# Rotary embedding of k and q moved from GpSimd to VectorE in a sparse-attention decoder step

### What does this kernel compute?

```python
def rope(x, pos):
    ...
    x1, x2 = xf[..., :half], xf[..., half:]
    return jnp.concatenate([x1 * cos - x2 * sin, x2 * cos + x1 * sin], axis=-1).astype(x.dtype)

def odd_mixer(h, past_k, past_v, past_kidx, w_in, w_out):
    ...
    q, k, v, qi, ki, wi = jnp.split(proj, [s1, s2, s3, s4, s5], axis=-1)
    q = rope(q.reshape(n, t, H_C, HEAD_DIM), pos_q)
    k = rope(k.reshape(n, t, KV_C, HEAD_DIM), pos_q)
    qi = rope(qi.reshape(n, t, H_IDX, D_IDX), pos_q)
    ki = rope(ki[:, :, None, :], pos_q)[:, :, 0]
    ...
    o = dsa_attention(q, k_all, v_all, qi, ki_all, wi * (H_IDX ** -0.5), pos_q, pos_k)
    return jnp.einsum('nte,ed->ntd', o.reshape(n, t, H_C * HEAD_DIM), w_out), k, v, ki

def dsa_attention(q, k, v, q_idx, k_idx, w_idx, pos_q, pos_k):
    n_sel = min(TOPK_MAX, k.shape[1] // 4)
    ...
        dots = jnp.einsum('nqhe,nke->nqhk', qi_blk, k_idx, preferred_element_type=jnp.float32) * idx_scale
        score = jnp.einsum('nqhk,nqh->nqk', jax.nn.relu(dots), wi_blk.astype(jnp.float32))
        _, sel = lax.top_k(score, n_sel)
        # softmax attention over the selected keys
```

### Which lines change?

The rotations of k and q, the doubled copy of k among them, are issued by VectorE in place of GpSimd. They use VectorE's own helper, with its two scratch tiles, and stand between rounds of the selection. GpSimd waits for the last rotated k before it stores k and v. One scratch tile of the selection (`ranked_b`) gets another address.

```diff
-    ranked_b = at("WORK", 2560, 257, 0, 64)
+    ranked_b = at("QT", 0, 257, 0, 64)
...
     @block.gpsimd
...
-        def turn_heads(x, heads, t):
...
-            linked(pool.tensor_tensor(a1, x1, sn, ALU.mult), pool.tensor_tensor(a2, x2, sn, ALU.mult),
-                   pool.tensor_tensor(x1, x1, cs, ALU.mult), pool.tensor_tensor(x2, x2, cs, ALU.mult))
-            pool.tensor_tensor(x1, x1, a2, ALU.subtract)
-            return pool.tensor_tensor(x2, x2, a1, ALU.add)
...
-        pool.wait_ge(S("idx_sum"), 4)
-        for t in range(NT):
-            rope_k(t)
+        pool.wait_ge(S("k_roped"), 2 * NT)
         both("dsa_k", A3, 0, 256, AX, "odd_out")
         both("dsa_v", A3, 256, 512, AX, "odd_out")
-        for n in range(2 * NT):
-            rope_q(n)
...
     @block.vector
...
+        def rope_k(t):
+            r = rows(t)
+            dve.wait_ge(S("proj_ev1"), upto("proj_ev1", 5 + t + 1))
+            rotate_heads(A3[0:r, t, 0:256], 4, t, "k_roped", 2 * t + 1)
+            if t >= 2:
+                dve.wait_ge(S("turned1"), upto("turned1", 7 + t - 1))
+            v.tensor_copy(kdup[t % 2][0:r, :].rearrange("p (g a d) -> p g a d", g=4, a=2),
+                          g3(A3[0:r, t, 0:256], 4).unsqueeze(2).broadcast_to([r, 4, 2, 64])).then_inc(S("k_roped"), 1)
+
+        def rope_q(n):
+            t, b = n % 5, 1 - n // 5
+            dve.wait_ge(S("proj_ev1"), upto("proj_ev1", 10 + n + 1))
+            rotate_heads(A0[0:rows(t), t, 512 * b:512 * b + 512], 8, t, "q_roped", n + 1)
...
         index_prompt(3)
+        rope_k(0)
         rank_sample(6, 8)
+        rope_k(1)
         rank_sample(8, 12)
+        rope_k(2)
         rank_sample(12, 16)
...
+        rope_k(3)
         rank_sample(16, 20)
+        rope_k(4)
         rank_sample(20, 24)
+        rope_q(0)
...
         rank_sample(24, 27)
+        rope_q(1)
         rank_sample(27, 30)
+        rope_q(2)
         rank_sample(30, 32)
         select_sample()
+        rope_q(3)
         select_prompt(1, 0, 4)
+        rope_q(4)
         select_prompt(1, 4, 8)
+        rope_q(5)
         select_prompt(1, 8, 12)
+        rope_q(6)
         select_prompt(1, 12, 16)
+        rope_q(7)
         qbd_half(1)
         select_prompt(2, 0, 2)
+        rope_q(8)
         select_prompt(2, 2, 4)
+        rope_q(9)
         qbd_half(0).then_inc(S("qbd1"), 1)
```

More of the change, by code:

```diff
@@ L339, in trunk @@
     rot = [at("WORK", 256 * i, 256) for i in range(2)]
-    rot_pool = [at("WORK", 3840 + 256 * i, 256) for i in range(2)]
     kdup = [at("WORK", 512 + 512 * i, 512) for i in range(2)]
@@ L706, in after_wait @@
             return pool.tensor_tensor(cell, cell, cell, ALU.mult)
-        turned_in = [0]
-        def turn_heads(x, heads, t):
[L712 to L722, removed]
-            linked(pool.tensor_tensor(a1, x1, sn, ALU.mult), pool.tensor_tensor(a2, x2, sn, ALU.mult),
-                   pool.tensor_tensor(x1, x1, cs, ALU.mult), pool.tensor_tensor(x2, x2, cs, ALU.mult))
-            pool.tensor_tensor(x1, x1, a2, ALU.subtract)
-            return pool.tensor_tensor(x2, x2, a1, ALU.add)
[L728 to L743, removed]
         def tables(l):
```

### Where does the old version spend its time?

The page is one execution under the profiler, slowest core; times in us unless marked ns, Lnnn a source line. Parts: engine busy times, 40 slices in busy tenths (PEclk is TensorE's granted clock), DMA queues, the critical chain, the costliest instruction groups (busy, mean ns, idle before and its releaser), DMA issues. The chain is left out here.

```text
span 1522.6 us, 28236 instructions
## 1 busy us (share of the span) xinstructions
PE 1347.2 (88%) x10889; PEld 760.9 (50%) x10890; DVE 575.6 (38%) x1420; ACT 304.9 (20%) x777; POOL 185.6 (12%) x469
## 2 busy tenths in 40 slices
PE   7999998899789989999499997888998799988990
PEld 3444454454555546555443444555646465555650
DVE  2169842252513111111547993665314322111115
ACT  2121143321100000001313114455501000000002
POOL 1010190001010000000201662000000100000002
PEclk9999999899889999999699999899998799999996
DMA  8523577774558999999401132333434479999975
GB/s 271 200 56 112 176 227 232 225 270 144 180 182 327 362 394 368 396 408 384 148 5 56 32 111 82 102 96 108 156 126 144 173 291 364 391 384 392 396 290 198
DMA packets 87385, 341.04 MB, mean 224 GB/s; under 512 B 25671, under 2 KB 32935, under 8 KB 73286
## 3 DMA queue, kind: packets, MB, share of 16 engines
q1 hardware_dynamic: 67246, 289.40, 51.9%
q0 software_dynamic: 10656, 37.56, 7.2%
q10 hardware_dynamic: 9344, 12.20, 2.3%
HBM read 309.00 MB, written 30.47 MB: 223 GB/s over the span
## 5 line engine op out<-in xcount | busy, mean ns | idle before, releaser
L1213 PE MATMUL banks<-arena 128*32 128x128 f32 (+1 forms) x4736 | 362.5, 336 | 24.2 <-DMA arena<-in_wstream 14.2
L1213 PEld LDWEIGHTS banks<-arena 128*32 128x32 f32 (+1 forms) x4736 | 242.0, 127 | 144.0 <-issue 50.3
L1241 PE MATMUL banks<-arena 128*64 128x512 f32 (+1 forms) x1184 | 173.5, 492 | 1.1 <-ACT arena L1693 1.1
L1798 DVE TENSOR_TENSOR arena<-arena,banks 128x256 f32<-128x256 f32 (+5 forms) x84 | 38.5, 459 | 278.6 <-PE banks L1213 182.8
L892 PE MATMUL banks<-arena 128*128 128x512 f32 x320 | 141.8, 597 | 0.5 <-DMA arena<-in_wstream 0.4
L2167 DVE COPY arena<-banks 128x256 f32<-128x256 f32 (+1 forms) x56 | 21.4, 382 | 291.9 <-PE banks L1226 285.6
L1798 DVE TENSOR_TENSOR arena<-banks,arena 128x512 f32<-128x512 f32 (+5 forms) x159 | 70.7, 474 | 134.9 <-ACT arena L1617 85.8
L1119 PE MATMUL banks<-arena 128*128 128x512 f32 x256 | 113.9, 602 | 3.6 <-ACT arena L1733 2.3
L920 PE MATMUL banks<-arena 128*128 128x512 f32 x256 | 116.4, 599 | 0.0
L1693 ACT ACTIVATE arena<-banks 128x512 f32<-128x512 f32 (+1 forms) x56 | 29.6, 529 | 372.1 <-PE banks L1241 372.1
L1241 PEld LDWEIGHTS banks<-arena 128*64 128x64 f32 (+1 forms) x1184 | 59.0, 123 | 84.2 <-issue 69.8
(11 more groups left out here) (282 smaller groups left out, 1459.3 us busy)
## 6 DMA issues: line engine op xcount, KB each, us to landing
arena<-in_wstream SPq DMA_DIRECT2D x109, 2048.0 KB, 13.3
arena<-in_fox_kt SPq DMA_DIRECT2D x64, 256.0 KB, 3.0
arena<-in_fox_v SPq DMA_DIRECT2D x64, 256.0 KB, 3.0
arena<-in_dsa_page SPq DMA_DIRECT2D x64, 256.0 KB, 3.0
expert_rows<-arena ACTq DMA_DIRECT2D x76, 128.0 KB, 9.0
expert_rows<-arena POOLq DMA_DIRECT2D x1, 6656.0 KB, 19.4
hn_scratch<-arena POOLq DMA_DIRECT2D x8, 512.0 KB, 3.0
expert_rows<-arena ACTq DMA_DIRECT2D x68, 32.0 KB, 8.3
```

Of the source, the lines that this page charges most:

```text
L1213: last = mm(bank(b, 0, 4 * n, n * j, n * j + n), x[:, c, :], w[:, c, 4 * n * j:4 * n * j + 4 * n], start=(c == 0), stop=(c == DC - 1))
L1241: last = mm(bank(3, 0, 8 * n, n * q, n * q + n), ht2[g % 2][:, 128 * i + n * j:128 * i + n * j + n], w[:, c, 8 * n * q:8 * n * q + 8 * n], ...
L1798: return v.tensor_tensor(out, x, y, op)
```

### How fast was the old version?

| | before |
|---|---|
| median of 3 runs | 1524.35 us (1524.17 to 1524.87) |
| profiled execution, its own time | 1524.35 us |
| its span in the profile | 1522.6 us |
| TensorE matmul busy | 1347.2 us (88%) |
| VectorE busy | 575.6 us (38%) |
| ScalarE busy | 304.9 us (20%) |
| GpSimd busy | 185.6 us (12%) |
| mean granted TensorE clock | 0.937 of full speed |

### What did the forecast say?

VectorE's stream ahead of layer 1's attention was taken as the bound: 38 us of rotations start the attention 27 us later, less 2 us of filled waits leaves 25 us, so 1549 us, 8 times in 10 between 1540 and 1557.

### Faster or slower?

New time over old: 1.0104, so slower.

The changed kernel takes 1540.62 us (median of 4 runs, 1538.39 to 1542.1) against 1524.26 us: 16.4 us slower, ratio 1.0104, 95% interval 1.009 to 1.0117.

What follows compares the result with a forecast made beforehand.

Steps and rivals of the forecast that it cites:

- That VectorE would become the last engine: Ahead of the attention: VectorE's selection ends at about 953.6 us, not 915.6, and attention starts 27 us later.
- That TensorE's waits for rotations would cost nothing more: In TensorE's projections ahead of the attention: waits for rotations add no further time, as VectorE stays last.
- The size of the rotations: In VectorE's stream ahead of the attention: k 10.8 us, q 25.3 us, waits about 2 us, together 38 us.
- The idle time and the small waits: Ahead of the attention: VectorE has 12.08 us idle, and some 2 us of its small waits are filled.
- That nothing behind the attention's start would get shorter: From the attention's start to the end: no part shortens, so the remaining 25 us of delay reach the end.
- The way out that the forecast had named: Filled waits, idle time and earlier weight loads for the experts take the delay back: 1521 us; faster had chance 0.02.

### Why the direction was right and the delay too large

The main cause of the slowdown is that VectorE's stream ahead of the attention became the longest one: the fifteen rotations add 31.6 us to it, and only about half of that is covered by idle time and by work that got shorter. The attention starts 14.63 us later, counted from the same turn of k on TensorE, and that carries to the end: the kernel got 16.4 us slower, 13.7 to 17.8 by the interval. The forecast was 25 us, from 1524 to 1549, with a range of 1540 to 1557. The measured 1540.62 us lies 0.6 us inside its lower end, and the median of all ten executions on record, 1539.6 us, just outside, so that the range held was luck: two terms of the sum were off, both to the same side.

- **That VectorE would become the last engine** was right. In the changed kernel it is busy 76 of the 80 us from 860 to 940, the chain of waits there is made of its rotations and selection, and the attention starts 1.2 us behind its last rotation (940.45 and 941.65 us). With k alone on VectorE, 9.0 us of rotations, it kept 6.85 us of idle time, GpSimd was last again, and the attention started 1.85 us later than before the change. With q alone it was last and the attention started 5.95 us later.

- **That TensorE's waits for rotations would cost nothing more** was right for the changed kernel. TensorE stands 14.8 us in front of turns whose rotation or copy is not done, and yet the delay is accounted for by VectorE's stream alone, as the sum below shows. Where VectorE is not last such waits do count: with k alone on VectorE, 1.55 of the 1.85 us were TensorE's waits for copies of k.

- **The size of the rotations was the first term that was off.** The forecast had 38 us: six operations of 421 ns for a piece of q, six of 288 ns and a copy for one of k, and 2 us for waits inside. Measured are 2.26 us a piece of q (ten, 22.6 us) and 1.80 us one of k (five, 9.0 us), waits included, 31.6 us in all. The operations have the durations that were read; but independent operations of VectorE start before the record of the one ahead has ended, so six of 420 ns take 2.23 us. A rotation of the indexer, of the same shape, stood in the trace of the kernel before as one group of six in 2.23 us: that group was the row to read, not the mean times the count.

```profile
775.55 2.23 DVE L1798 TENSOR_TENSOR arena<-arena 128x256 f32<-128x256 f32 x6
```

- **What GpSimd had cost VectorE was missing altogether.** GpSimd's rotations ran beside VectorE's selection and lengthened those operations of VectorE that read two tiles of SBUF or copy or scale within it: 64x64 copies took 596 and 675 ns in the mean beside GpSimd and some 190 without it, a 128x520 scalar operation 1066 and 491 ns. With the rotations left out of the kernel before, its same selection, with its scratch tile where it had been, ended 3.86 us earlier. So the change gives back 3.9 us of the time that it adds. The other way round, with GpSimd doing its old rotations on scratch data beside the changed kernel, VectorE's 128x256 operations went from 420 to 701 ns in the mean and the attention started 19.0 us later still; a rotation that fell into a pause of GpSimd kept its 2.23 us.

- **The idle time and the small waits were right.** 12.04 us of idle time stood ahead of the attention before, and 2.0 us ahead of the small copies; both were filled, and 1.2 us remain behind the last rotation.

- **That nothing behind the attention's start would get shorter** fits the two profiled executions, each of them a single one: from there to the end it was 595.0 us before and 594.1 us after. The way out that the forecast had named, weight loads that get ahead while the attention is late and shorten the experts' waits, would have had to show there; 0.9 us is less than single executions of one kernel differ by (1522.68 to 1524.87 us before, 1538.39 to 1542.1 us after).

The sum with what was measured: from the first turn of a doubled k on TensorE, VectorE's stream ends after 69.24 us when the rotations are left out, after 73.10 us in the kernel before and after 98.57 us in the changed one. Against the kernel without rotations the changed one's is 31.6 - 2.2 = 29.4 us longer by its parts and 29.3 by the trace, where 2.2 us is a wait in that kernel which the rotations fill. Of this, 3.9 us had been there before the change as GpSimd's cost, which leaves 25.5 us; less the 12.04 us of idle time, plus the 1.2 us that remain, 14.6 us. The forecast's 25 us was 6.4 us too much in the rotations and 3.9 us too much for the relief that it did not see. The 1.8 us between that and the measured 16.4 us lie within the interval; no trace shows a place for them.

The Trainium skill has the rule behind the relief, in "SBUF — State Buffer", section "Who interferes with whom": a VectorE instruction with two inputs in SBUF contends with a GpSimd instruction that reads SBUF, copies and scalar operations may contend too, and one with a single SBUF input outside the two-port modes does not. The traces agree: sums and products of two SBUF tiles went from 420 to 701 ns, 64x64 copies from some 190 to 432 and 613, and MAX8 over one tile of 520 columns stayed at 701 to 703 ns with and without GpSimd.

### What carries over to other kernels?

Price a move between two engines that share data by the gap that is left at the consumer: here 12 us of idle time on the receiving engine took the five rotations of k almost free, and the ten of q not. Read the cost of a helper from a whole group of it in the timeline, start to start, since durations times counts overstate a run of independent operations. And ask which operations of the receiving engine the leaving engine had slowed: take that back in the sum, or, if both stay busy side by side, add it.

### What did the runs show of the hardware?

VectorE and GpSimd working on SBUF at once cost VectorE far more than one 128x512 sum had suggested (0.83 us beside GpSimd and 0.69 us without it): one rotation of q, 2.23 us alone, took 5.28 us beside GpSimd's rotation. GpSimd pays as well, and which of the two loses more is not the same each time: beside that sum, two of GpSimd's 128x128 operations took 0.78 and 0.90 us in place of 0.46. What decides it no run here shows. Beside VectorE's sample selection in the kernel before, one of its 128x256 operations, 0.72 us elsewhere, took 1.65 us:

```profile
888.02 1.32 DVE L1964 TENSOR_TENSOR_SCAN arena<-arena 128x520 f32<-128x520 f32 x1
888.21 1.65 POOL L726 TENSOR_TENSOR arena<-arena 128x256 f32<-128x256 f32 x1
```
